# Backward state scan: another order of VectorE's work, rotary sums on VectorE instead of GpSimd, and a wider one-column tile

## What was changed

In the 24 backward slots VectorE now first splits and fills the rows and multiplies the state by its decay (fade), then does the rotary products, then, in odd slots, the rotary sums, and last the addition (back_step). GpSimd does the rotary sums of the later slots only. The tile low_row grows from 1 to 16 columns, of which only the first is used, so that the tiles allocated behind it (h_hi, h_lo and those of the front and the late phase alone) move to other addresses.

```diff
@@ rope sums on GpSimd
-                if slot and units[slot - 1].rope and units[slot - 1].u == 1:
+                if slot > first_forward and units[slot - 1].rope and units[slot - 1].u == 1:
                     rope_sums(units[slot - 1])
@@ rotate, on VectorE
                 last.then_inc(sem["l_taken"][1], 1)
-
-            def back_step(j):
+                if unit.n < first_forward:
+                    dve.wait_ge(sem["l_taken"][1], unit.ropes_before // 2 + 1)
+                    for a, op in ((0, ALU.subtract), (1, ALU.add)):
+                        nc.vector.tensor_tensor(stage[:, a, :], a_turned[:, a, :], stage[:, a, :], op
+                                                ).then_inc(sem["l_staged"][a], 1)
+
+            def fade(j):
                 dve.wait_ge(sem["b_state"], state_ready(j))
...
                 nc.vector.tensor_tensor(by_head(following), by_head(now), per_head(st["total"][:, NT - 1 - j, HEADS:]),
                                         ALU.mult).then_inc(sem["f_kept"], 1)
+
+            def back_step(j):
+                following = state[:, (j + 1) % 3, :]
                 dve.wait_ge(sem["f_kept"], j + 1)
                 dve.wait_ge(sem["b_added"], j + 1)
                 nc.vector.tensor_tensor(following, following, work[:, :], ALU.add).then_inc(sem["b_state"], 1)
@@ scan, on VectorE
                         fill_rows(slot - first_round)
-                    back_step(slot)
+                    fade(slot)
@@ the order of a slot on VectorE
             for slot, unit in enumerate(units):
-                if slot >= first_forward:
-                    scan(slot)
+                scan(slot)
                 if unit.rope:
...
                     rotate(unit)
                 if slot < first_forward:
-                    scan(slot)
+                    back_step(slot)
@@ build
-            st["low_row"] = late.enter_context(nc.sbuf_tensor("low_row", [P, 1], F32))
+            st["low_row"] = late.enter_context(nc.sbuf_tensor("low_row", [P, HEADS], F32))[:, 0:1]
```

## What the kernel has to compute

```python
h = rms_norm(x, norm_in)
q, k, v, z_attn, z_ssd, xbc, dt_f, dt_b = split(h @ w_in)
xs, b_mat, c_mat = split(silu(conv(xbc)))
# both scans go over chunks of 128 tokens, the backward one from the end
for chunk in chunks:
    states_in[chunk] = state
    state = state * exp(acum_end[chunk]) + b_mat[chunk].T @ (decay_to_end * dt * xs)[chunk]
y_ssd = rms_norm((y_fwd + y_bwd + d_skip * xs) * silu(z_ssd), norm_ssd)
# rotary embedding of q and k, ahead of three dilated window attentions
q = concat(q1 * cos - q2 * sin, q2 * cos + q1 * sin)
y = rms_norm(x + concat(y_ssd, attention(q, k, v) * silu(z_attn)) @ w_out, norm_f)
```

## Where the time went without the edit

| | |
|---|---|
| time before, median of 3 runs | 3710.94 us (3709.19 to 3713.93) |
| the profiled execution | 3708.78 us, its span 3707.1 us |
| TensorE (PE) busy | 3593.9 us, 97% |
| VectorE (DVE) busy | 2070.0 us, 56% |
| GpSimd (POOL) busy | 1517.8 us, 41% |
| ScalarE (ACT) busy | 1438.5 us, 39% |
| 1095 to 1295 us (backward scan): PE, DVE, POOL busy | 170.0, 102.1, 120.1 of 200 us |
| 1295 to 2262 us (forward scan): PE, DVE, POOL busy | 951.3, 436.9, 576.9 of 967 us |

### Its profile

The page is one execution under the profiler, slowest core; times in us unless marked ns, Lnnn a source line. Parts: engine busy times, 40 slices in busy tenths (PEclk is TensorE's granted clock), DMA queues, the critical chain, the costliest instruction groups (busy, mean ns, idle before and its releaser), DMA issues. The chain is left out here.

```text
span 3707.1 us, 57799 instructions
## 1 busy us (share of the span) xinstructions
PE 3593.9 (97%) x20917; PEld 2807.0 (76%) x20917; DVE 2070.0 (56%) x4446; ACT 1438.5 (39%) x3713; POOL 1517.8 (41%) x1390
## 2 busy tenths in 40 slices
PE   6999999999998899999999999999999998999998
PEld 5887887887775577677777777777777776888887
DVE  2283056217525443455345536888888888555554
ACT  3122122312211024223433246887888785222222
POOL 4444444444344654676566653432432334000000
PEclk9999999999999999999999999999999999999999
DMA  4434343422345635443553445554554445444442
GB/s 164 173 102 137 122 142 99 128 85 85 102 138 203 210 111 183 163 134 124 163 198 119 140 130 150 138 139 129 136 132 118 124 137 173 161 161 158 155 155 101
DMA packets 366867, 520.86 MB, mean 141 GB/s; under 512 B 23243, under 2 KB 253203, under 8 KB 364563
## 3 DMA queue, kind: packets, MB, share of 16 engines
q1 hardware_dynamic: 330131, 402.15, 34.3%
q0 software_dynamic: 27072, 94.39, 8.5%
q10 hardware_dynamic: 9408, 20.97, 1.6%
HBM read 333.52 MB, written 183.89 MB: 140 GB/s over the span
## 5 line engine op out<-in xcount | busy, mean ns | idle before, releaser
L1928 ACT ACTIVATE attn_p_sb<-attn_p_sb,attn_o_sb 128x256 f32<-128x256 f32 (+1 forms) x1152 | 534.8, 466 | 165.5 <-DVE attn_o_sb L1969 159.9
L1969 DVE CUSTOM_DVE_ANT_0 attn_p_sb<-attn_s_ps,shared_rows 128x256 f32<-128x256 f32 (+1 forms) x1152 | 368.8, 376 | 43.4 <-PE attn_s_ps L1861 41.3
L1198 PE MATMUL late_out<-h_hi,shared_rounded 128*128 128x512 f32 x1152 | 304.8, 417 | 1.7 <-PEq L209 1.7
L531 DVE SCALAR_TENSOR_TENSOR shared_space<-front_chan,front_consts,shared_space 128x1024 f32<-128x1024 f32 (+2 forms) x144 | 295.3, 2051 | 5.1
L1874 PE MATMUL attn_pt_ps<-ident,attn_p_sb 128*128 128x128 f32 x1920 | 278.9, 282 | 1.8 <-ACT attn_p_sb L1928 1.8
L1198 PEld LDWEIGHTS late_out<-h_hi,shared_rounded 128*128 128x128 f32 x1152 | 218.4, 191 | 76.9 <-issue 28.8
L1889 PE MATMUL attn_ot_ps<-attn_pt_sb,attn_v 128*64 128x128 f32 x3840 | 273.3, 280 | 0.0
L1874 PEld LDWEIGHTS attn_pt_ps<-ident,attn_p_sb 128*128 128x128 f32 x1920 | 204.1, 141 | 84.0 <-ACT attn_p_sb L1928 61.6
L525 DVE TENSOR_SCALAR shared_space<-front_chan,front_consts 128x1024 f32<-128x1024 f32 (+2 forms) x36 | 53.9, 1498 | 375.2 <-ACT front_chan L399 375.2
L1467 DVE COPY_PREDICATED late_m<-masks,late_seg 128x512 f32<-128x512 uint32 x96 | 70.4, 734 | 330.1 <-ACT late_m L1350 330.1
L1889 PEld LDWEIGHTS attn_ot_ps<-attn_pt_sb,attn_v 128*64 128x64 f32 x3840 | 203.8, 136 | 48.1 <-issue 48.1
(11 more groups left out here) (251 smaller groups left out, 8058.1 us busy)
## 6 DMA issues: line engine op xcount, KB each, us to landing
front_w_raw<-w_in POOLq DMA_DIRECT2D x84, 512.0 KB, 4.1
shared_first_lanes<-s_o SPq DMA_DIRECT2D x24, 1584.0 KB, 6.5
s_o<-attn_o_sb SPq DMA_DIRECT2D x128, 264.0 KB, 3.0
late_xb<-s_xb SPq DMA_DIRECT2D x48, 640.0 KB, 6.1
shared_space<-w_in POOLq DMA_DIRECT2D x70, 256.0 KB, 3.8
shared_first_lanes<-w_in POOLq DMA_DIRECT2D x70, 256.0 KB, 4.5
s_zs<-shared_space SPq DMA_DIRECT2D x48, 256.0 KB, 2.0
s_v<-shared_space SPq DMA_DIRECT2D x48, 256.0 KB, 2.0
```

The lines of the kernel that those rows point to most:

```text
L531: nc.vector.scalar_tensor_tensor(a, chan[n % 2][:, k:k + conv.tokens], consts[:, at:at + 1], a, ALU.mult, ALU.add).then_inc(sem["tap_done" ...
L1198: last = nc.tensor.matmul(out[u][:, :], w[s][:, k, :], h[:, k, half], start=first, stop=h is h_lo and k == KT - 1)
L1928: last = nc.scalar.activation(cut, cut, ACT.Exp, scale=-1.0, bias=o_sb[g // 4 % ring][:, g % 4, h, VW:OW], accum_out=o_sb[g // 4 % ring][: ...
L1969: last = nc.vector.tensor_tensor_reduce(out=p_sb[g % 4][:, h, 0:width], in0=s_ps[g % 2][h][:, 0:width], in1=mask[:, step.pattern.strip(ste ...
```

## Measured

The edit saved 1.2% of the run time.

| | before | after |
|---|---|---|
| median | 3711.39 us (3709.19 to 3713.93, 4 runs) | 3664.70 us (3660.09 to 3669.58, 4 runs) |
| ratio | | 0.9875, 95% interval 0.9858 to 0.9892 |
| span of the profiled execution | 3707.1 us | 3658.2 us |

What follows compares the result with a forecast made beforehand. The prediction took TensorE to set the pace in the backward scan, with its gaps as what can be won. From 3711 us it took 25 for the gaps and 4 for the moved tiles: 3682 us, 3664 to 3702 in 8 of 10 cases.

Steps and rivals of the forecast that it cites:

- TensorE's gaps in the backward scan: Backward scan: TensorE stood still 21.9 us before the scan's product and 6.1 us before the turns, 28.0 us to be won.
- VectorE's remaining 4 us behind a projection: Backward scan: rotary products, odd-slot sums and addition take about 4.0 us, within the next 24 products' roughly 6 us.
- fear that waits for stores would stay: Backward scan: VectorE's waits for stores of the stage, 19.8 and 6.4 us, stay and may cost something.
- 25 us for the backward scan: Backward scan: 25 of the 28 us that TensorE stood still were counted as gain.
- 4 us for the wider tile: Late products: moved tiles may be worth 8 ns on each of 1,728, 14 us, either sign; 4 us taken as gain.

## Afterwards

### Why the prediction was right, and short in size

**The cause.** In the backward scan TensorE had waited for VectorE, VectorE for GpSimd's rotary sums, and GpSimd, in order, for the DMA of xb (the chunk of x that it weighs) ahead of those sums. TensorE's idle time there went from 28.1 to 2.2 us and the stretch from 219.0 to 182.7 us. Letting GpSimd do the sums ahead of the weighing, with everything else as before, took 3679.8 us against 3711.2; moving them to VectorE alone took 3681.3. Either gives about 30 us, and the new order on VectorE alone 14.4 us (3696.8). What counted was the sums' place behind that wait, not the length of the wait: with the sums on VectorE alone GpSimd still waited 72.5 us for xb, against 76.5 before. SyncE, which issues the loads of xb and the stores of the sums in order, had stood 85.6 us at those stores; that this delayed the loads was argued and not shown. Sums and order together, with the tile left narrow, took 3677.1 us against 3711.7, 34.6 us of the 46.7: the two overlap, since both shorten the same wait.

**The step that held.** The prediction named TensorE's gaps in the backward scan, 28.0 us, as what can be won, and reckoned that VectorE's remaining 4 us behind a projection would be ready before the next one ends. In the two slots read from the trace after, the state came 4.9 and 3.5 us behind the projection's end. The gaps shrank from 28.1 to 2.2 us, and the wait for the addition from 19.0 to 0.5 us. Its fear that waits for stores would stay did not come true: 26.2 us became 5.2, and SyncE now comes to those stores with little wait for the sums.

**The term that was too small.** The 3664.7 us measured lie some 17 us under the forecast of 3682 and only 0.7 us inside its range (3664 to 3702); single executions of the kernel lay between 3660 and 3670 us, so that they fell inside is in part luck. Of the 17 us 11 come from one term. The prediction counted 25 us for the backward scan, idle time alone. The stretch became 36.3 us shorter (219.0 to 182.7), because the same 720 matmuls also took 10.4 us less busy time (190.9 to 180.5). The granted clock shows most of that. These are short stretches of the trace before the change, around two of TensorE's waits for VectorE:

```profile
1107.00:1110.00 3.00, 3.00 (x15) 2.49 (x14) 1.70 (x3) 0.00 (x1) 2.71 (x3) 1.00 0.67 262
1110.00:1113.00 3.00, 1.36 (x8) 0.67 (x6) 3.00 (x4) 0.22 (x1) 2.54 (x3) 1.00 0.55 136
1113.00:1116.00 3.00, 1.44 (x3) 0.82 (x4) 1.98 (x3) 0.37 (x1) 0.37 (x1) 0.91 1.03 408
1116.00:1120.00 4.00, 4.00 (x11) 2.58 (x10) 3.69 (x6) 0.00 (x0) 1.57 (x2) 0.64 0.75 269
```

Behind start and end stand the length and TensorE's busy time; the third figure from the end is the granted clock. TensorE was busy 1.36 and 1.44 of 3 us, and then the clock fell to 0.91 and 0.64 in the mean: for a part of this time it stood at 1.2 GHz instead of 2.4. Four slices of about 28 us each had 0.94 in the mean and the others 1.00, so 0.06 x 110.8, some 6.6 us, were lost to it over the scan. Not every wait cost it: from 1147 to 1174 us TensorE was idle for 7.8 of 27 us at a granted clock of 1.00. After the change the stretch shows 1.00 throughout. The longest matmul of the backward scan fell with it, before and after:

```profile
L1207 PE MATMUL late_work<-late_scaled,late_xb x96: 591/592/1194, 1073.2 to 1284.3; 128*128 128x512 f32 x96
```

```profile
L1207 PE MATMUL late_work<-late_scaled,late_xb x96: 590/592/697, 1069.8 to 1244.9; 128*128 128x512 f32 x96
```

The Trainium skill ("TensorE: Matmul & The Clock Gate", Part 1: The HAM clock gate) says that an idle TensorE falls back to 1.2 GHz and returns to 2.4 GHz after sustained work; this trace agrees on the two levels, with 1194 and 592 ns for the same matmul, though TensorE was not wholly idle before this fall but busy 1.36 and 1.44 of 3 us. The other 3.8 us of busy time fit what each wait takes from the overlap of products. Here are the turn of the rows and the scan's product behind it, before with a wait between them and after without:

```profile
1159.02 0.60 PE L1275 MATMUL late_seg<-ident,shared_space 128*128 128x128 f32 x4
1161.05 1.95 PE L1207 MATMUL late_work<-late_scaled,late_xb 128*128 128x512 f32 x4 [1.43 <-DVE late_state L1440]
```

```profile
1161.17 0.60 PE L1275 MATMUL late_seg<-ident,shared_space 128*128 128x128 f32 x4
1161.61 1.88 PE L1207 MATMUL late_work<-late_scaled,late_xb 128*128 128x512 f32 x4
```

Without the wait the second group begins 0.16 us before the first has ended, and it takes 0.07 us less. TensorE waited 18 times in the scan before and 3 times after; 15 times 0.23 us are 3.5 us, an estimate from these rows.

**The term that stays open.** The prediction took 4 us for the wider tile (low_row, 16 columns instead of 1), "with either sign", from 8 ns between the products with one tile of weights (shared_rounded) and the others, though one group of the others took 393 ns and not 389. The sign was a gain, but the step was 3 ns: products with that tile take 394 ns in the median instead of 397 in each trace with the wide tile, and the first late projection starts at 1060.5 to 1062.7 us with it against 1064.1 to 1066.4 without. By the times it is 3 us alone (ratio 0.9994, 0.9985 to 1.0003) and 10.7 us between the medians of the two full kernels. The forward scan differs by up to 12 us between traces with the same tile, which hides the rest. Neither was it tried why an address changes a product by 3 ns, nor shown that these 3 ns are what gives the time.

### What to carry to other kernels

Where an engine waits for a cheap operation, look at what stands ahead of that operation in its engine's queue: here one reordered call on GpSimd gave 31 of the 35 us that sums and order gave together. When short gaps on TensorE are priced, add the time that its matmuls can lose behind them, read from the granted clock in narrow stretches and from the overlap that a gap ends; here the idle time that went was 26 of the 36 us. Work that doesn't depend on the newest result belongs ahead of the wait for it (14.4 us here, alone).

### What the runs showed of the hardware

Moving the matmul operands by widening a tile of one column to 16 changed the median of some products from 397 to 394 ns in the late phase, and in the front those with the shared tile as weights by 2 to 3 ns (395 to 392 and 396 to 394), while those with it as the moving operand went from 394 to 396. The net is small, and nothing here tells the rule. Rotary sums on VectorE, which read and write SBUF alone, took 678 ns at least, 694 in the median and 2505 at most for the same 128x512 elements, while the rotary products out of PSUM stayed between 673 and 693 ns. The trace after the change shows what goes with it: all ten sums that took over 0.8 us ran beside a weighing or splitting of GpSimd (L955, L943), and eleven of the other fourteen ran beside neither. No run took this work of GpSimd away.
